# Transposes in a state-space scan: DMA transposes from ScalarE's queue in place of TensorE

**Trace summary.** The page is one execution under the profiler, slowest core; times in us unless marked ns, Lnnn a source line. Parts: engine busy times, 40 slices in busy tenths (PEclk is TensorE's granted clock), DMA queues, the critical chain, the costliest instruction groups (busy, mean ns, idle before and its releaser), DMA issues.

```text
span 3426.4 us, 57541 instructions; the slowest of 8 cores (3388.4 to 3426.4 us)
## 1 busy us (share of the span) xinstructions
PE 3011.2 (88%) x15014; PEld 1409.3 (41%) x15300; DVE 1818.7 (53%) x2689; ACT 1641.6 (48%) x3391; POOL 1391.4 (41%) x1418
## 2 busy tenths in 40 slices
PE   2567688797999999999999999999999999979988
PEld 1223244343444444444444444444444444434433
DVE  3232787464772638444662648354753558366422
ACT  2223565343563547454653547454654557466421
POOL 2223376243671237421661247322662247316511
PEclk9789799999999999999999999999999999988999
DMA  9998667679434543444344543444334433422334
GB/s 281 289 310 255 209 200 202 212 235 310 155 117 143 175 140 110 142 157 148 115 131 146 168 130 110 144 166 143 122 124 161 153 124 105 161 86 87 105 111 135
DMA packets 263180, 558.23 MB, mean 163 GB/s; under 512 B 18290, under 2 KB 150102, under 8 KB 262870
## 3 DMA queue, kind: packets, MB, share of 16 engines
q1 hardware_dynamic: 252710, 537.37, 49.7%
q10 hardware_dynamic: 10160, 17.15, 1.8%
HBM read 489.45 MB, written 65.01 MB: 162 GB/s over the span
## 4 chain that ended last, share of the span: by engine, by line
PE 65%; DMA 8%; issue 8%; ACT 7%; DVE 7%; SPq 3%; POOL 1%; ACTq 0%; DVEq 0%; POOLq 0%
PE PS L849 32%; PE PS L875 15%; PE PS L993 6%; PE PS L899 4%; DMA sb_xT<-ffn_in 2%; PE PS L944 2%; DVE sb_mix L1322 2%; DMA sb_stg<-ffn_out 2%; PE PS L939 1%; DVE sb_th L1287 1%; DMA sb_stg<-ffn_in 1%; SPq L714 1%; ACT sb_th L1058 1%; SPq L704 1%; ACT sb_th L1068 1%
## 5 line engine op out<-in xcount | busy, mean ns | idle before, releaser
L849 PE MATMUL PS<-sb_hTf,sb_ringF 128*128 128x512 bf16 x5481 | 1332.1, 388 | 151.7 <-DVE sb_th L1287 85.3
L849 PEld LDWEIGHTS PS<-sb_hTf,sb_ringF 128*128 128x128 bf16 x5632 | 551.1, 100 | 830.4 <-issue 282.2
L875 PE MATMUL PS<-sb_gT,sb_ringF 128*128 128x512 bf16 x2746 | 621.7, 381 | 13.0 <-DVE sb_ringF L1249 4.6
L1452 POOL TENSOR_TENSOR sb_acc<-sb_acc,sb_sqb 128x512 f32<-128x512 f32 x224 | 286.3, 1278 | 779.4 <-ACT sb_sqb L1044 771.2
L1322 DVE SCALAR_TENSOR_TENSOR sb_mix<-sb_mix,sb_vecs 128x512 f32<-128x512 f32 x480 | 401.0, 840 | 147.1 <-ACT sb_mix L1112 113.4
L1291 DVE TENSOR_TENSOR sb_gT<-sb_th,PS 128x512 bf16<-128x512 f32 x352 | 241.7, 687 | 343.3 <-PE PS L849 303.3
L875 PEld LDWEIGHTS PS<-sb_gT,sb_ringF 128*128 128x128 bf16 x2816 | 272.6, 98 | 332.2 <-issue 26.0
L849 PE MATMUL PS<-sb_mix,sb_ringM 128*128 128x512 bf16 x1495 | 368.2, 389 | 27.9 <-ACT sb_mix L1106 19.2
L1044 ACT ACTIVATE sb_sqb<-sb_xT 128x512 f32<-128x512 f32 x224 | 137.9, 624 | 330.4 <-DVE sb_xT L1301 256.3
L1301 DVE SCALAR_TENSOR_TENSOR sb_xT<-PS,sb_gatec,sb_xT 128x512 f32<-128x512 f32 x128 | 95.9, 749 | 327.9 <-PE PS L875 327.9
L849 PEld LDWEIGHTS PS<-sb_mix,sb_ringM 128*128 128x128 bf16 x1536 | 152.3, 100 | 219.2 <-issue 51.0
(11 more groups left out here) (138 smaller groups left out, 4025.4 us busy)
## 6 DMA issues: line engine op xcount, KB each, us to landing
sb_ringF<-scr_a SPq DMA_DIRECT2D x154, 512.0 KB, 4.3
sb_ringF<-scr_b SPq DMA_DIRECT2D x154, 512.0 KB, 3.9
sb_ringF<-scr_o SPq DMA_DIRECT2D x112, 512.0 KB, 4.3
sb_ringM<-scr_cv SPq DMA_DIRECT2D x70, 512.0 KB, 4.7
sb_xT<-ffn_in SPq DMA_DIRECT2D x58, 512.0 KB, 11.2
sb_ringM<-scr_mo SPq DMA_DIRECT2D x56, 512.0 KB, 3.8
sb_xT<-w_ada SPq DMA_DIRECT2D x44, 512.0 KB, 7.6
sb_ringF<-scr_o SPq DMA_DIRECT2D x56, 384.0 KB, 3.5
```

What stands on the lines that cost most here:

```text
L849: mm = e.matmul(bank(s), lhsT=wview(r, u)[:, kc, q * 128:(q + 1) * 128], rhs=h[:, kc, :], start=(kc == 0), stop=(kc == 7))
L875: mm = e.matmul(bank(first), lhsT=wview("F", u)[:, kk, (dc % 2) * 128:(dc % 2 + 1) * 128], rhs=gT[:, k, :], start=(k == 0), stop=(k == NJ ...
L1452: e.tensor_tensor(out=acc[:], in0=acc[:], in1=sqb[:, P.sq_n[t, n, kc] % 2, :], op=ALU.add).then_inc(g_acc.sem, 1)
```

**Old kernel.**

- time, median of 3 runs (lowest to highest): 3777.74 us (3419.29 to 3870.63)
- profiled execution, its own time / span: 3427.95 us / 3426.4 us
- TensorE matmul busy: 3011.2 us (88%)
- VectorE busy: 1818.7 us (53%)
- ScalarE busy: 1641.6 us (48%)
- GpSimd busy: 1391.4 us (41%)
- mean DMA rate: 163 GB/s

**Reference program.**

```python
xbc = jax.nn.silu(causal_depthwise_conv(xbc, conv_w, conv_b))
xs, Bm, Cm = jnp.split(xbc, [SSM_WIDTH, SSM_WIDTH + SSM_GROUPS * SSM_STATE], axis=-1)   # 1536, 512, 512
...
scores = jnp.einsum('bclgn,bcmgn->bcglm', Cc, Bc)
M = scores[:, :, :, None] * jnp.exp(segsum(a))
y_diag = jnp.einsum('bcgrlm,bcmgrp->bclgrp', M, xd)                    # xd = xs * dt
states = jnp.einsum('bcmgn,bcmgrp->bcgrpn', Bc, xd * decay_states[..., None])
...
y = ssd_chunked(xs, dt, A, Bm, Cm) + d_skip * xs                        # 24 heads of 64, 4 groups
y = y.reshape(b, s, SSM_WIDTH) * jax.nn.silu(z)
yg = y.reshape(b, s, SSM_GROUPS, SSM_WIDTH // SSM_GROUPS)
yg = yg * lax.rsqrt(jnp.mean(yg * yg, axis=-1, keepdims=True) + NORM_EPS)
...
return jnp.concatenate([y_pool, y_ssm], axis=-1) @ w_out
```

**Change tried.**

`xtok` holds the transposed inputs and B of two stretches of 128 positions. It is filled by DMA transposes that ScalarE issues: 16 for the inputs (128 x 384) and 4 for B (128 x 512) in each block of 512 positions, part of them during the convolution, the others 8 items ahead during the scan. Each normalised result (128 x 384) is sent back into `xbc` by one more, 16 per block. `xbc` is laid out by stretches of 128 positions. `yn` becomes four buffers, and the square's unused output goes to them.

```diff
+    turn = {4: [("xB", t, 0), ("xB", t, 1)], 11: [("xt", t, 0), ("xt", t, 4)], 14: [("xt", t, 1), ("xt", t, 5)],
+            17: [("xt", t, 2), ("xt", t, 6)]}
...
-        out.append([("cv", t, n)] + ([("cs", t, n - 1)] if n > 0 else []) + after.get(n, []))
+        out.append([("cv", t, n)] + ([("cs", t, n - 1)] if n > 0 else []) + turn.get(n, []) + after.get(n, []))
...
-    out[-1].append(("cs", t, 19))
+    out[-1] += [("cs", t, 19), ("xt", t, 3), ("xt", t, 7)]
...
-    for m in range(MT):
-        for q, off in enumerate((21, 24, 27)):
-            if sl == 12 * m + off:
-                out.append(("yT", t, m, q))
+            if name == "yn":
+                out.append(("yT", t, (sl - off) // 3))
+    if sl >= 5 and (sl - 5) % 3 == 0 and (sl - 5) // 3 < NI - 8:
+        out.append(("xt", t, (sl - 5) // 3 + 8))
+    if sl in (15, 27):
+        out.append(("xB", t, sl // 12 + 1))
...
-        xbc = sb("xbc", [128, 20, T], BF16)
+        xbc = sb("xbc", [128, MT, 20, 128], BF16)
+        xtok = sb("xtok", [128, 2, 16, 128], BF16)
...
             def pe_T(s):
-                for q in range(3):
-                    e.transpose(out=bank_bf(s)[:, q * 128:(q + 1) * 128], in_=xbc[:, 3 * g + q, ck(i)], identity=ident[:])
-                e.transpose(out=bank_bf(s)[:, 384:512], in_=xbc[:, 12 + g, ck(i)], identity=ident[:])
-                e.matmul(bank(s)[:, 256:384], lhsT=xbc[:, 12 + g, ck(i)], rhs=xbc[:, 16 + g, ck(i)],
+                e.matmul(bank(s, 128), lhsT=xbc[:, i // 4, 12 + g, :], rhs=xbc[:, i // 4, 16 + g, :],
                          start=True, stop=True).then_inc(p_T.sem, 1)
...
-            def pe_yT(s):
...
-                for i in range(4):
-                    mm = e.transpose(out=bank_bf(s)[:, i * 128:(i + 1) * 128], in_=yn[:, (4 * q + i) * 128:(4 * q + i + 1) * 128],
-                                     identity=ident[:])
...
-            def act_T(s):
-                e.wait_ge(p_T.sem, p_T[t, i])
-                e.copy(out=pxb[i % 2], in_=bank_bf(s)).then_inc(a_pxb.sem, 1)
+            def act_xt(s):
+                _, t, i = s
+                before = (t, i - 8) if i >= 8 else (t - 1, i + 8)
+                if before[0] >= 0:
+                    e.wait_ge(v_xdd.sem, v_xdd[before])
+                    e.wait_ge(g_xsD.sem, g_xsD[before])
+                g = i % 4
+                e.wait_ge(a_xbc.sem, a_xbc[t, 8 + 3 * g + 2])
+                e.dma_start_transpose(out=xtok[:, (i // 4) % 2, 3 * g:3 * g + 3, :],
+                                      in_=xbc[:, i // 4, 3 * g:3 * g + 3, :].rearrange("p b n -> p (b n)")).then_inc(d_xt[i % 8].sem, 16)
+            def act_xB(s):
...
+                e.dma_start_transpose(out=xtok[:, m % 2, 12:16, :], in_=xbc[:, m, 12:16, :].rearrange("p b n -> p (b n)")).then_inc(d_xB[m % 2].sem, 16)
...
             def act_yT(s):
-                e.wait_ge(p_yT.sem, p_yT[t, m, q])
-                e.copy(out=xbc[:, 4 * q:4 * q + 4, m * 128:(m + 1) * 128],
-                       in_=bank_bf(s).rearrange("p (k n) -> p k n", k=4)).then_inc(a_yT.sem, 1)
+                _, t, i = s
+                g = i % 4
+                e.wait_ge(a_yn.sem, a_yn[t, i])
+                e.dma_start_transpose(out=xbc[:, i // 4, 3 * g:3 * g + 3, :],
+                                      in_=yn[g]).then_inc(d_yT[g].sem, 16)
```

More of the change, by code:

```diff
@@ L308, in __init__ @@
         self.before = {}
-        fixed = {"T": 4, "yT": 4, "s0": 3, "s1": 7, "yd": 5, "st": 5}
+        fixed = {"T": 4, "s0": 3, "s1": 7, "yd": 5, "st": 5}
         held = {}
@@ L448, in build_program @@
         gT = sb("gT", [128, NJ, T], BF16)
-        xbc = sb("xbc", [128, 20, T], BF16)
-        xbc_f = xbc[:].rearrange("p k n -> p (k n)").bitcast(F32)
+        xbc = sb("xbc", [128, MT, 20, 128], BF16)
+        xbc_f = xbc[:].rearrange("p m k n -> p (m k n)").bitcast(F32)
         ring = {"F": sb("ringF", [128, RF, 8, 256], BF16), "M": sb("ringM", [128, RM, 8, 256], BF16)}
+        xtok = sb("xtok", [128, 2, 16, 128], BF16)
         sz = sb("sz", [128, MT, 1536], BF16)
@@ L460, in build_program @@
         dtc = sb("dtc", [128, 8, MT * NH], F32)
-        mix = sb("mix", [128, 6720], F32)
+        mix = sb("mix", [128, 6216], F32)
         hTm = mix[:, 0:2048].bitcast(BF16).rearrange("p (k n) -> p k n", k=KC)
@@ L470, in build_program @@
         smk = [mix[:, 2304 + 128 * i:2304 + 128 * (i + 1)] for i in range(2)]
-        pxb = [mix[:, 2560 + 256 * i:2560 + 256 * (i + 1)].bitcast(BF16) for i in range(2)]
         xd = [mix[:, 3072 + 192 * i:3072 + 192 * (i + 1)].bitcast(BF16).rearrange("p (h d) -> p h d", h=6) for i in range(2)]
@@ L475, in build_program @@
         t1 = [mix[:, 4992 + 384 * i:4992 + 384 * (i + 1)].rearrange("p (h d) -> p h d", h=6) for i in range(2)]
-        yn = mix[:, 5760:6528].bitcast(BF16)
-        junk = mix[:, 6528:6720].bitcast(BF16)
+        yn = [mix[:, o:o + 192].bitcast(BF16) for o in (2560, 2752, 5760, 5952)]
         PS = st.enter_context(nc.psum_tensor("PS", [128, 4096], F32))
@@ L498, in build_program @@
         heads = lambda i: slice((i % 4) * 6, (i % 4) * 6 + 6)
+        xs_tok = lambda i: xtok[:, (i // 4) % 2, 3 * (i % 4):3 * (i % 4) + 3, :].rearrange("p b c -> p (b c)")
         ck = lambda i: slice((i // 4) * 128, (i // 4) * 128 + 128)
@@ L533, in build_program @@
         d_stg = [sig("stg%d" % i, [cb for cb in P.stage_buf if P.stage_buf[cb] == i], 16) for i in range(10)]
+        d_xt = [sig("xt%d" % j, [k for k in K("xt") if k[1] % 8 == j], 16) for j in range(8)]
+        d_xB = [sig("xB%d" % j, [k for k in K("xB") if k[1] % 2 == j], 16) for j in range(2)]
+        d_yT = [sig("yT%d" % j, [k for k in K("yT") if k[1] % 4 == j], 16) for j in range(4)]
         p_vr = sig("p_vr", [1, 2])
@@ L554, in build_program @@
         p_yd = sig("p_yd", K("yd"))
-        p_yT = sig("p_yT", K("yT"))
         a_A = sig("a_A", [0])
@@ L579, in build_program @@
         a_dst = sig("a_dst", K("d3"))
-        a_pxb = sig("a_pxb", K("T"))
         a_e0 = sig("a_e0", K("s0"))
@@ L585, in build_program @@
         a_yn = sig("a_yn", K("yn"))
-        a_yT = sig("a_yT", K("yT"))
         v_id = sig("v_id", [0])
@@ L803, in bank_free @@
                 elif k == "T":
-                    e.wait_ge(a_pxb.sem, a_pxb[a])
                     e.wait_ge(v_smk.sem, v_smk[a])
-                elif k == "yT":
-                    e.wait_ge(a_yT.sem, a_yT[a])
                 elif k == "s0":
@@ L952, in pe_s1 @@
                 bank_free(yo)
-                e.matmul(bank(yo, 384), lhsT=xbc[:, 16 + i % 4, ck(i)], rhs=flat(state_bf[:, heads(i), :]),
+                e.matmul(bank(yo, 384), lhsT=xbc[:, i // 4, 16 + i % 4, :], rhs=flat(state_bf[:, heads(i), :]),
                          start=True, stop=True).then_inc(p_yo.sem, 1)
@@ L957, in pe_st @@
                 _, t, i = s
-                e.wait_ge(a_pxb.sem, a_pxb[t, i])
+                m = i // 4
+                e.wait_ge(d_xB[m % 2].sem, d_xB[m % 2][t, m])
                 e.wait_ge(v_xdd.sem, v_xdd[t, i])
                 bank_free(s)
-                e.matmul(bank(s, 384), lhsT=pxb[i % 2][:, 384:512], rhs=flat(xdd[i % 2]), start=True, stop=True).then_inc(p_st.sem, 1)
+                e.matmul(bank(s, 384), lhsT=xtok[:, m % 2, 12 + i % 4, :], rhs=flat(xdd[i % 2]), start=True, stop=True).then_inc(p_st.sem, 1)
             def pe_yd(s):
@@ L970, in pe_yd @@
                 mm.then_inc(p_yd.sem, 1)
-            def pe_yT(s):
-                _, t, m, q = s
-                e.wait_ge(a_yn.sem, a_yn[t, 4 * m + 3])
-                bank_free(s)
-                for i in range(4):
-                    mm = e.transpose(out=bank_bf(s)[:, i * 128:(i + 1) * 128], in_=yn[:, (4 * q + i) * 128:(4 * q + i + 1) * 128],
-                                     identity=ident[:])
-                mm.then_inc(p_yT.sem, 1)
             def pe_mo(s):
@@ L988, in pe_mo @@
                     e.wait_ge(a_pl.sem, a_pl[t, 3])
-                    e.wait_ge(a_yT.sem, a_yT[t, 3, 2])
+                    for g in range(4):
+                        e.wait_ge(d_yT[g].sem, d_yT[g][t, 12 + g])
                 for kk in range(8):
                     k = 8 * p + kk
-                    rhs = ymP[:, k, :] if k < 4 else xbc[:, k - 4, :]
-                    mm = e.matmul(bank(first), lhsT=wview("M", u)[:, kk, (dc % 2) * 128:(dc % 2 + 1) * 128], rhs=rhs,
+                    rhs = ymP[:, k, :].rearrange("p (m l) -> p m l", m=MT) if k < 4 else xbc[:, :, k - 4, :]
+                    mm = e.matmul(bank(first).rearrange("p (m l) -> p m l", m=MT), lhsT=wview("M", u)[:, kk, (dc % 2) * 128:(dc % 2 + 1) * 128], rhs=rhs,
                                   start=(k == 0), stop=(k == 15))
@@ L998, in pe_prog @@
                     "cv": pe_cv, "z": pe_z, "pl": pe_pl, "d0": pe_d0, "d2": pe_d2, "T": pe_T, "s0": pe_s0, "s1": pe_s1,
-                    "st": pe_st, "yd": pe_yd, "yT": pe_yT, "mo": pe_mo}
+                    "st": pe_st, "yd": pe_yd, "mo": pe_mo}
             pe_setup()
```

(44 more changed lines are left out.)

**Predicted.** TensorE was taken to bound the scan beside the feed-forward matmuls, with ScalarE on the path. ScalarE's 115 us less 51 us saved made about 65 us more than 3,428 us: 3,490 us predicted, range 3,350 to 3,700.

**Effect.** Slower: a run takes 2.1% more time than it did.

The change makes the kernel slower by about 2%: ratio 1.0209, 95% interval 1.0180 to 1.0237, so that more or less than 2% stays open. Over ten runs of each the medians are 3496.2 us with the change and 3435.3 us before. The first three runs of before, with their median of 3777.74 us, held two of the slower executions, those in which the cores of a die show a lower granted clock, and every comparison leaves such executions, or the cores of such a die, out: what remains is 3414 to 3440 us before and 3491 to 3496 us with the change. In the two profiled executions the median span of cores 0 to 3 (die 0) went from 3413.0 to 3482.4 us: 69 us.

What follows compares the result with a forecast made beforehand.

Steps and rivals of the forecast that it cites:

- what TensorE gains: Scan items and output transposes: 29 us from 128 items and 22 us from 96 groups, 51 us in all.
- what ScalarE loses: ScalarE's ordered stream in the scan: about 0.9 us x 128 items = 115 us, from some 1.2 us more per item.
- the transfers: The DMA transposes' own transfers: the prediction has no term for them, only for their issue.
- The base of the forecast: All forecast times and chances stand against the 3,428 us of the profiled execution.
- what TensorE's busy time hides: Four transposes per scan item look dear by busy time, but removing them frees only about 0.23 us.
- the hold of an issue: ScalarE's queue: a transposing DMA issue estimated at about 1 us, three times a plain one, 288 us for 288.
- how much of the hold is paid: Scan: of some 1.2 us more per item on ScalarE, over half on the chain, about 0.9 us x 128.
- The other way out: Issue holds ScalarE only about 0.3 us, its copy leaves the chain: near 3,340 us; faster by over 2% given 0.20.
- The high end: Top of the range, 3,700 us: an issue of 1.5 us or more, with which ScalarE becomes the bound.

**Why the prediction had the cause right and the sizes wrong.**

The main cause of the measured outcome: a transposing DMA holds the queue of the engine that issues it for 1.2 us, and the 288 of them stand in ScalarE's ordered stream, ahead of the exponentials that VectorE and, behind it, TensorE wait for. With the same DMAs issued from SyncE's queue the cores took 3348 us (median span of the cores, as all such figures here); with ScalarE issuing them 3479 us, and 3486 us on another chip; before the change 3409 to 3413 us; with no transposing DMA at all but a ScalarE copy of 1.19 us in each place, 3477 us. TensorE's wait for the VectorE addition that frees its bank shows the chain: 54.0 us on core 0 with the change, 75.9 us with those copies, 1.4 us with SyncE issuing, 0.2 us before.

The steps that failed are the sizes of the terms: what TensorE gains was put at 51 us and is 31, what ScalarE loses was put at 115 us and is 95, and the transfers, which were put at nothing, cost about 5. The base failed as well: the number was a forecast of a loss against the profiled execution only, and one of a gain against the median listed for the kernel before.

- **The base of the forecast.** It was slower, 3,490 us, against the 3,428 us of the profiled execution: 62 us, 1.8%. Measured were 3496 us and 2.1% slower. But the kernel before was listed with a median of 3777.74 us over three runs; against that, 3,490 reads as a gain of 7.6%, and the change brought a loss. Ten runs put before at 3435 us. The prediction named its base, but did not say that the listed median was none, and why.
- **Right: what TensorE's busy time hides.** Transposes overlap the matmuls behind them, so they were priced by the delay of the next weights' matmul (0.23 us for four), not by 0.56 us of busy time. **Its sum was too large**: 51 us was forecast, and with as many of TensorE's transposes put back as before, and nothing else, the cores took 3374 us against 3343 without: 31 us. Probably part of TensorE's time there is spent waiting anyhow; that is not shown.
- **Right, with too small a number: the hold of an issue.** About 1 us was estimated, 1.20 us measured. The reason given for it, that the command covers 24 to 32 small blocks, was poor: 128x384 took 1.196 us and 128x512 1.222 us. Only 128x2048 took much more, 3.3 us.
- **Too large: how much of the hold is paid.** The prediction let over half of ScalarE's net 1.2 us per item, in the sum 0.9 us, count: 115 us. In the runs the holds cost 131 us (3479 less 3348) of 345 us, or 0.38 us for every us held; the copies that went had been worth 36 us (3410 less 3374), so ScalarE's net part is 95 us. It also put all of the loss at the scan's items. In the one block of 512 positions looked at, the stretch of the convolution, with 10 of the block's 36 issues, became 3.5 us longer and the scan 4.2 us.
- **Left out: the transfers themselves.** About 5 us (3348 less 3343), hardly clear of the spread between executions, with 29.4 MB more and 123,904 packets. With SyncE issuing, TensorE waited 3.6 us for late loads of weights on core 0, and not at all for the same loads without the transposes.
- Together: 31 and 36 us freed, 5 and 131 us added, 69 us net. These are differences of the same few times and add up by construction. The check from outside is the pair of profiled executions, 3413.0 and 3482.4 us: 69 us. The forecast of 65 us came near by luck: 20 us too much on TensorE's side and 20 us too much on ScalarE's cancelled.
- **The other way out was real.** It said that an issue that barely held ScalarE would end near 3,340 us, 88 us below before. With the hold moved to SyncE the cores took 3348 us, 62 us below before. Only its condition was false for ScalarE.
- **The high end was not reached.** ScalarE did not become the bound: in the scan window of one block it has 74.75 us of work and some 28 us of holds (22 issues, one of them of 2.5 us) in 127.5 us.

The Trainium skill, "VectorE: DVE Perf Modes", section "The three transpose paths", gives 390 ns for a 128x128 transpose on TensorE and 1309 ns by DMA. The same page of the Trainium skill, section "Rules for kernel authors", says to take TensorE where PSUM will do as the destination. The order of the two agrees here: four transposes delayed TensorE's next weights' matmul by 0.28 us together with a product, and a DMA of three such blocks landed after 3.9 us. But latency decided next to nothing in these runs. The DMAs were issued long ahead, and from SyncE's queue they came out 62 us ahead of TensorE's transposes with ScalarE's copies.

**What to carry to other kernels.**

Before moving work to DMA, price the issue on the engine that must issue it, by its own length and its place in that engine's ordered stream; a DMA that is free as a transfer can still cost its issuer more than the copy it replaces. Issue from the queue whose engine has nothing else on the path: the same DMAs from SyncE turned a loss of 2% into a gain of 62 us. Fewer and longer holds are no cure by themselves: with 64 of the 288 issues saved, but two holds of 3.3 us in each block's scan, the cores took 3526 us. And set a forecast against a time that is known to hold: here a median of three runs lay 350 us above the profiled execution.

**What the runs showed of the hardware that was not expected.**

- The queue's hold by a transposing DMA is nearly flat from 128x384 to 128x512 (1.196 and 1.222 us on ScalarE, 1.18 us for 128x384 on SyncE) and 2.6 us at the least, 3.3 us in the middle, for 128x2048.
- An issue holds the instruction stream and not the arithmetic ahead of it: an issue began at 1719.03 and lasted 1.20 us, and the exponential ahead of it in the stream began at 1719.56 us:

```profile
1719.03 1.20 ACTq L1149 DMA_TRANSPOSE sb_xtok<-sb_xbc  x1
1719.56 0.48 ACT L1163 ACTIVATE sb_mix<-PS 128x384 f32<-128x384 f32 x1
```

- Part of the loss may be TensorE's clock. Its mean grant fell from 0.961 to 0.955 (median of cores 0 to 3). The trace holds grants of full and of half speed only (2.4 and 1.2 GHz), so that is 266 us at 1.2 GHz before (2 x 0.039 x 3413) and 313 us after, 47 us more. An estimate from these means: at most half of that, 24 us, if TensorE was busy in all of it. It comes with the new waits: the kernel with ScalarE's copies in place of the issues has 0.955 too, the one that issues from SyncE 0.961.
- Per byte the transposes kept the DMA engines busy 1.7 times as long as the weights' stream (4.5% of their time for 29.4 MB, against 49.6% for 537 MB). The Trainium skill, "Advanced Engine Details and Errata", section "X-Bar Transpose (TRN2)", calls them as fast as regular DMAs, at about 90% of a copy's bandwidth; these rows, taken beside other traffic, show less. At this volume it cost about 5 us.
